# Modulation with plain f32 products in four column groups and 4 MB weight transfers

### What is the reference?

```python
s_l, s_c = jax.nn.silu(c), jax.nn.silu(c_ctx)
for i in range(DEPTH):          # DEPTH = 2
    m_l = jnp.split((s_l @ w_mod[i] + b_mod[i])[:, None, :], 6, axis=-1)
    m_c = jnp.split(s_c @ w_mod[i] + b_mod[i], 6, axis=-1)
    h = jnp.concatenate([modulate(rms_norm(x_c, g_pre_mix[i]), m_c[0], m_c[1]),
                         modulate(rms_norm(x_l, g_pre_mix[i]), m_l[0], m_l[1])], axis=1)
    proj = h @ w_in[i]
    ...  # three mixers, output projection, expert-choice MoE
```

### Which lines change?

The products are now plain f32, on 32 columns of weights of which two are silu(c) and the others zero. The eight row blocks go to the four column groups of TensorE in turn, so that each of four groups of 32 output partitions holds the sum of two blocks. ScalarE copies these partial sums to a tile, and a second product with a 0/1 selector of two columns joins the four groups; VectorE adds the joined rows to the bias. `w_mod` comes in six transfers of 4 MB (1024 columns). The semaphores now have fixed numbers, and the projecting part and the attention each end with a barrier that clears theirs. The selector (`cst[:, O_SEL:O_SEL + 2] = (p % 32) == arange(2)`) is part of the constants, and `g.silu` is a tile of `[P, KD, 32]`.

```diff
@@ -108,21 +110,22 @@
 
 
 
-    NCHUNK, SLOTS, W, HW, SPLITS = 6 * D // 512, 3, 512, 256, 3
+    NCHUNK, SLOTS, W, HW = 6, 3, D, 512
     with ExitStack() as stack:
         a = Scope(nc, stack)
 
-        fm, qkv = (v.rearrange("p a b -> p (a b)") for v in (g.fm[:, :, :], g.qkv[:, :, :]))
-        wm = [v.rearrange("p (k n) -> p k n", k=KD) for v in (fm[:, 0:KD * W], fm[:, KD * W:2 * KD * W], qkv[:, 0:KD * W])]
-        w_hi, w_lo = (a.sb("mod_w" + n, [P, SPLITS, KD, HW], F32R) for n in ("_hi", "_lo"))
+        fm = g.fm[:, :, :].rearrange("p a b -> p (a b)")
+        own = a.sb("mod_w", [P, SLOTS - 1, KD, W])
+        wm = [fm[:, 0:KD * W].rearrange("p (k n) -> p k n", k=KD)]
+        wm += [own[:, n, :, :] for n in range(SLOTS - 1)]
+        part = a.sb("mod_part", [P, 2, W])
         rows = a.sb("mod_rows_sb", [2, 6, D])
-        gains = a.sb("mod_gains", [2, 4, D])
+        gains = g.qkv[0:2, :, :].rearrange("p a b -> p (a b)")[:, 0:4 * D].rearrange("p (a b) -> p a b", a=4)
         rowsf = rows[:, :, :].rearrange("s a b -> s (a b)")
-        ps = a.ps("mod_ps", [2, 2, 512])
+        ps, sps = a.ps("mod_ps", [P, 2, W]), a.ps("mod_sps", [2, 2, W])
         w_loaded = [g.sem(f"mod_w_loaded{s}") for s in range(SLOTS)]
-        w_high, w_low = g.sem("mod_w_high"), g.sem("mod_w_low")
         rows_loaded = g.sem("mod_rows_loaded")
-        prod = g.sem("mod_product")
+        prod, kept, joined = g.sem("mod_product"), g.sem("mod_kept"), g.sem("mod_joined")
         biased = g.sem("mod_biased")
         folded = g.sem("mod_folded")
         stored = g.sem("mod_stored")
@@ -138,16 +141,15 @@
                 sync.dma_start(rowsf, at(g.b_mod, layer).partition_broadcast(2)).then_inc(rows_loaded, 16)
                 sync.dma_start(gains[:, :, :].rearrange("s a b -> s (a b)"),
                                at(g.gains, layer).partition_broadcast(2)).then_inc(rows_loaded, 16)
-                load(1, 1)
-                load(2, 2)
-                sync.wait_ge(g.stream_copied, 32)
-                for t in range(NT):
-                    sync.dma_start(j.x[:, t, :], g.stream[t * P:(t + 1) * P, :]).then_inc(j.x_loaded[t], 16)
-                with sync.Fori(1, NCHUNK // SLOTS) as i:
-                    for s in range(SLOTS):
-
-                        sync.wait_ge(w_low, (i - 1) * 2 * SLOTS + 2 * s + 2)
-                        load(i * SLOTS + s, s)
+                for s in range(1, SLOTS):
+                    load(s, s)
+                for s in range(SLOTS):
+                    sync.wait_ge(prod, 2 + s + 1)
+                    load(SLOTS + s, s)
+                    if s == 0:
+                        sync.wait_ge(g.stream_copied, 32)
+                        for t in range(NT):
+                            sync.dma_start(j.x[:, t, :], g.stream[t * P:(t + 1) * P, :]).then_inc(j.x_loaded[t], 16)
                 for c in range(PJ_RAW):
                     load_w_in(sync, g, j, layer, c)
                 sync.wait_ge(folded, 4)
@@ -156,65 +158,56 @@
 
             @block.scalar
             def _(act):
-                def body(i, last):
-                    for s in range(SLOTS):
-                        act.wait_ge(w_loaded[s], i * 16 + 16)
-                        for half in range(2):
-
-                            n = 2 * s + half
-                            act.wait_ge(prod, i * 2 * SLOTS + n + 1)
-                            act.activation(w_hi[:, n % SPLITS, :, :], wm[s][:, :, half * HW:half * HW + HW], ACT.Copy).then_inc(w_high, 1)
-                            if last:
-                                j.norm.square(act, n, lambda e, t: e.wait_ge(j.x_loaded[t], 16))
-
-                assert 2 * SLOTS == NT
-                with act.Fori(0, NCHUNK // SLOTS - 1) as i:
-                    body(i, False)
-                body(NCHUNK // SLOTS - 1, True)
+                for c in range(NCHUNK):
+                    act.wait_ge(prod, 2 + c + 1)
+                    if c >= 2:
+                        act.wait_ge(joined, c - 1)
+                    act.activation(part[:, c % 2, :], ps[:, c % 2, :], ACT.Copy).then_inc(kept, 1)
+                    if c >= NCHUNK - NT // 2:
+                        for t in range(2):
+                            j.norm.square(act, 2 * (c - NCHUNK + NT // 2) + t, lambda e, t: e.wait_ge(j.x_loaded[t], 16))
                 j.norm.sqrt(act)
 
             @block.tensor
             def _(pe):
-                pe.sem_inc(prod, SPLITS)
-                pe.sem_inc(biased, 2)
-                with pe.Fori(0, NCHUNK // SLOTS) as i:
-                    for n in range(2 * SLOTS):
-                        pe.wait_ge(w_low, i * 2 * SLOTS + n + 1)
-                        pe.wait_ge(biased, i * 2 * SLOTS + n + 1)
-                        for k in range(KD):
-                            for m, (c, wk) in enumerate(((g.silu_hi, w_hi), (g.silu_lo, w_hi), (g.silu_hi, w_lo))):
-                                mm = pe.matmul(ps[:, n % 2, 0:HW], c[:, k, :], wk[:, n % SPLITS, k, :],
-                                               start=(k == 0 and m == 0), stop=(k == KD - 1 and m == 2))
-                        mm.then_inc(prod, 1)
+                pe.sem_inc(prod, 2)
+
+                def join(c):
+
+                    pe.wait_ge(kept, c + 1)
+                    if c >= 2:
+                        pe.wait_ge(biased, c - 1)
+                    for h in range(0, W, HW):
+                        mm = pe.matmul(sps[:, c % 2, h:h + HW], g.cst[:, O_SEL:O_SEL + 2], part[:, c % 2, h:h + HW], start=True, stop=True)
+                    mm.then_inc(joined, 1)
+
+                for c in range(NCHUNK):
+                    s = c % SLOTS
+                    pe.wait_ge(w_loaded[s], 16 * (c // SLOTS + 1))
+                    if c >= 2:
+                        pe.wait_ge(kept, c - 1)
+                    for k in range(KD):
+                        quarter = slice(32 * (k % 4), 32 * (k % 4) + 32)
+                        for h in range(0, W, HW):
+                            mm = pe.matmul(ps[quarter, c % 2, h:h + HW], g.silu[:, k, :], wm[s][:, k, h:h + HW], start=(k < 4), stop=(k >= 4))
+                    mm.then_inc(prod, 1)
+                    if c:
+                        join(c - 1)
+                join(NCHUNK - 1)
 
             @block.vector
             def _(dve):
                 dve.wait_ge(rows_loaded, 32)
-                with dve.Fori(0, NCHUNK // SLOTS) as i:
-                    def low(n):
-                        s, half = n // 2, n % 2
-                        dve.wait_ge(w_high, i * 2 * SLOTS + n + 1)
-                        dve.tensor_tensor(w_lo[:, n % SPLITS, :, :], wm[s][:, :, half * HW:half * HW + HW],
-                                          w_hi[:, n % SPLITS, :, :].bitcast(F32), ALU.subtract).then_inc(w_low, 1)
-
-                    def bias(n):
-                        dve.wait_ge(prod, i * 2 * SLOTS + n + 1 + SPLITS)
-                        c = i * SLOTS * W + n * HW
-                        dve.tensor_tensor(rowsf[:, ds(c, HW)], ps[:, n % 2, 0:HW], rowsf[:, ds(c, HW)],
-                                          ALU.add).then_inc(biased, 1)
-
-                    low(0)
-                    for n in range(1, 2 * SLOTS):
-                        low(n)
-                        bias(n - 1)
-                    bias(2 * SLOTS - 1)
-                dve.wait_ge(biased, 2 + 2 * NCHUNK)
+                for c in range(NCHUNK):
+                    dve.wait_ge(joined, c + 1)
+                    dve.tensor_tensor(rowsf[:, c * W:c * W + W], sps[:, c % 2, :], rowsf[:, c * W:c * W + W],
+                                      ALU.add).then_inc(biased, 1)
+                dve.wait_ge(biased, NCHUNK)
 
                 for sec, gain, pre in ((1, 0, True), (2, 1, False), (4, 2, True), (5, 3, False)):
                     dve.scalar_tensor_tensor(rows[:, sec, :], rows[:, sec, :], 1.0 if pre else 0.0, gains[:, gain, :],
                                              ALU.add, ALU.mult).then_inc(folded, 1)
                 j.norm.roots(dve)
-
 
 
 
@@ -2194,24 +2187,22 @@
 
 
     def __init__(self, nc, stack):
-        self.nc, self.stack, self.nums = nc, stack, []
+        self.nc, self.stack, self.next_sem = nc, stack, FIRST_SEM
 
     def sem(self, name):
-        s = self.stack.enter_context(self.nc.semaphore(name))
-        self.nums.append(s.num)
+        s = self.stack.enter_context(self.nc.semaphore(name, num=self.next_sem))
+        self.next_sem += 1
         return s
 
     @contextmanager
     def semaphores(self):
 
-        outer, nums = self.stack, self.nums
+        outer, first = self.stack, self.next_sem
         with ExitStack() as stack:
-            self.stack, self.nums = stack, []
+            self.stack = stack
             yield
-            first, last = min(self.nums), max(self.nums)
-            assert last - first + 1 == len(self.nums)
-            self.nc.all_engine_barrier(sems_to_clear=range(first, last + 1))
-        self.stack, self.nums = outer, nums
```

(20 more changed lines are left out.)

### What did one profiled run look like?

How to read it: one execution, slowest core, us unless ns; L and a number is a source line. 1 busy time by engine, 2 the same in 40 slices (tenths; PEclk the granted TensorE clock), 3 DMA queues, 4 the chain that set the end, 5 groups by cost and what they waited for, 6 DMA issues and landing times. The chain is left out here.

```text
span 3360.4 us, 58401 instructions
## 1 busy us (share of the span) xinstructions
PE 2794.8 (83%) x23412; PEld 2247.4 (67%) x23412; DVE 2079.2 (62%) x2419; ACT 1434.7 (43%) x1547; POOL 526.2 (16%) x406
## 2 busy tenths in 40 slices
PE   5799899588866799999926899985886669999994
PEld 3599776388755577777614898773885557777773
DVE  4633554644353789989836433556454459998985
ACT  4311443222221577777625112442221337777773
POOL 0202000133212111211010210002222211121101
PEclk9899897698876899999968898996898769999997
DMA  9320000000124699999757210000002359999994
GB/s 332 126 72 20 23 0 0 4 1 0 69 83 194 249 379 382 383 383 385 282 213 254 88 44 23 1 1 4 1 0 69 139 221 372 385 381 383 387 380 140
DMA packets 132276, 575.58 MB, mean 171 GB/s; under 512 B 12396, under 2 KB 35692, under 8 KB 82668
## 3 DMA queue, kind: packets, MB, share of 16 engines
q1 hardware_dynamic: 124968, 548.46, 42.7%
q0 software_dynamic: 7168, 25.17, 3.2%
HBM read 537.84 MB, written 38.90 MB: 172 GB/s over the span
## 5 line engine op out<-in xcount | busy, mean ns | idle before, releaser
L1934 ACT ACTIVATE ff_w_hi<-ff_w_raw 128x2048 fp32r<-128x2048 f32 x376 | 720.0, 1917 | 309.9 <-PE ex_gp L1858 128.2
L1981 DVE TENSOR_TENSOR ff_w_lo<-ff_w_raw,ff_w_hi 128x2048 fp32r<-128x2048 f32 x376 | 835.4, 2282 | 13.9 <-ACT ff_w_hi L1934 13.9
L2003 POOL DMA_INDIRECT summed<-ex_ye,ex_sent x32 | 90.2, 2819 | 920.1 <-issue 683.8
L1852 PE MATMUL ex_up<-ff_w_hi,ex_xe_hi 128*96 128x512 f32 x512 | 203.1, 397 | 5.9 <-ACT ff_w_hi L1934 5.9
L186 PE MATMUL mod_ps<-mod_w_hi,silu_hi 128*2 128x256 f32 x384 | 111.2, 290 | 115.9 <-DVE mod_w_lo L197 114.9
L1852 PE MATMUL ex_gp<-ff_w_hi,ex_xe_hi 128*96 128x512 f32 x512 | 204.0, 398 | 3.3 <-DVE ex_xe_lo L2036 3.3
L1852 PE MATMUL ex_yp<-ff_w_hi,ex_hidT_hi 128*96 128x512 f32 x512 | 202.4, 395 | 3.7 <-DVE ex_hidT_lo L2036 3.7
L1853 PE MATMUL ex_yp<-ff_w_hi,ex_hidT_lo 128*96 128x512 f32 x512 | 202.6, 396 | 0.0
L1853 PE MATMUL ex_gp<-ff_w_hi,ex_xe_lo 128*96 128x512 f32 x512 | 202.4, 395 | 0.0
L1853 PE MATMUL ex_up<-ff_w_hi,ex_xe_lo 128*96 128x512 f32 x512 | 201.9, 394 | 0.0
L590 PE MATMUL pj_ps<-pj_w_hi,pj_hT_hi 128*128 128x256 f32 (+1 forms) x576 | 164.2, 285 | 3.4 <-DVE pj_w_lo L516 3.4
(11 more groups left out here) (317 smaller groups left out, 7062.8 us busy)
## 6 DMA issues: line engine op xcount, KB each, us to landing
ff_w_raw<-w_e_gate SPq DMA_DIRECT2D x128, 1024.0 KB, 6.8
ff_w_raw<-w_e_up SPq DMA_DIRECT2D x128, 1024.0 KB, 9.9
ff_w_raw<-w_e_down SPq DMA_DIRECT2D x128, 1024.0 KB, 8.5
fm<-w_mod SPq DMA_DIRECT2D x16, 2048.0 KB, 8.2
pj_w<-w_in SPq DMA_DIRECT2D x20, 1024.0 KB, 5.4
qkv<-w_mod SPq DMA_DIRECT2D x8, 2048.0 KB, 10.6
mo_w<-w_out SPq DMA_DIRECT2D x2, 4096.0 KB, 17.5
stream<-ff_h SPq DMA_DIRECT2D x16, 512.0 KB, 2.6
```

Of the source, the lines that this page charges most:

```text
L1852: pe.matmul(out[:, half, :], hi(2 * q + i), w_hi[:, i, cols], start=(q == 0 and i == 0), stop=False)
L1934: act.activation(f.w_hi[:, n % HI_SLOTS, :, :], f.w_raw[:, n % RAW_SLOTS, :, :], ACT.Copy).then_inc(s.hi, 1)
L1981: eng.tensor_tensor(f.w_lo[:, n % HI_SLOTS, :, :], f.w_raw[:, n % RAW_SLOTS, :, :], f.w_hi[:, n % HI_SLOTS, :, :].bitcast(F32), ALU.subtra ...
L2003: pool.indirect_dma_start(g.summed[:, :], bass.IndirectOffsetOnAxis(sent[:, u:u + 1], 0), ye[:, u, :], None, compute_op=ALU.add).then_inc( ...
```

### How long did it take before?

| what | value |
|---|---|
| median of 3 runs | 3364.59 us |
| the profiled execution: its time, its span | 3362.08 us, 3360.4 us |
| granted TensorE clock, mean | 0.884 of full speed |
| busy share: TensorE, VectorE, ScalarE, GpSimd | 83%, 62%, 43%, 16% |
| `mod_ps` products (three lines of 384) | 111.2, 111.0, 110.8 us busy |
| `fm<-w_mod`, 16 transfers of 2048 KB, issue to landing | 8.2 us median |
| `qkv<-w_mod`, 8 transfers of 2048 KB, issue to landing | 10.6 us median |
| first `w_mod` load of the first layer issued at | 5.92 us |
| last GpSimd add of layer 1, first load of layer 2 | ends 1726.48 us, issued 1736.86 us |

### What was predicted before the run?

The modulation was taken to be bound by weight transfers with holes; filling them and shortening the tail saves 24 us over two layers, four barriers give back 6, so 3347 us, range 3334 to 3361, with 0.88 for faster by over 0.2%.

### What happened to the run time?

New time over old: 1.0052, so slower.

The kernel takes 3382.52 us (median of 5 runs, 3381.85 to 3386.21) where the kernel before takes 3364.95 us on the same chip: a ratio of 1.0052, 95% interval 1.0039 to 1.0065. It is slower, by 0.5%. The profiled execution spans 3380.7 us, 20.3 us more than before, at a mean granted clock of 0.868 in place of 0.884.

A forecast was written before the change was run, and what follows sets the result against it.

The forecast's parts named there:

- The transfers would run without holes: Modulation: with 12 MB queued, some 32 MB at 390 GB/s put the last weights at 86 us, second layer about 1812 us.
- The column groups would overlap at least in pairs: Modulation products on TensorE: column groups overlap, so a chunk takes 7.7 us, not 13.7, under its transfer's 11 us.
- A plain f32 product of 512 columns would cost 0.85 us: Modulation on TensorE: 128-column products start every 0.21 to 0.24 us, so 512 columns cost about 0.85 us.
- A tail of 13.5 us behind the last landing, and 24 us saved in all: Modulation's end: products 7.7 us, two joins of 1.7, bias sum 1.3, some clock loss; ends about 99.5 and 1825.5 us.
- Four new barriers would cost 6 us: Four new barriers with clears, an estimated 1.5 us each, give back 6 us of the saving.
- The step that failed: Whole kernel: only the modulations' 24 us saved and the barriers' 6 us given back were priced, nothing for later stages.
- The way to the other side that I named: Modulation: groups don't overlap, products at 13.7 us a chunk outlast transfers, barriers leave 3371 us; 0.06 within 0.2%, 0.06 slower.

### Why was the prediction wrong?

I forecast 3347 us (3334 to 3361) and got 3382.5. The direction was wrong, although the modulation became shorter, and by more than I said.

**The transfers would run without holes: right but for a dip at the start.** A queue of 12 MB should put the last weights of the first layer at 86 us. The last chunk's products start at 85.6 us, and the transfers ran at 384 GB/s from 6 to 91 us, where they had run at 337 (from 6 to 100.5 us). For the second layer I had 28.3 MB land at 1812 us; at 390 GB/s from 1736.9 us that sum gives 1809.5. Its last products began 74.7 us after its first load.

**The column groups would overlap at least in pairs, 7.7 us a chunk in place of 13.7: right in kind, too high.** The 16 products of 512 columns of a chunk (one transfer of 4 MB), 32 records in the trace, take 5.0 to 5.9 us; a record takes 0.43 to 0.45 us where nothing overlaps (the eight of the joins take 3.60), so 32 in a row would take some 13.7, and they overlap 2.6 times in the 5.3 us of the last chunk. The Trainium skill, "TensorEngine Tiling (Array Packing)", section "Key Properties", says that different tiles can run products in parallel; the trace agrees.

**A plain f32 product of 512 columns would cost 0.85 us: right, but by luck.** I had taken it from nine products of 128 columns in 2.18 us, in the attention of the kernel before. Those nine are records, and a plain f32 product leaves two of them (the 192 products of the modulations are 384 records), so a product there costs twice what I read. But TensorE had half its clock there (the column ahead of the last two):

```profile
359.84:362.02 2.18, 2.18 (x13) 2.18 (x13) 0.63 (x2) 0.84 (x2) 0.00 (x0) 0.50 0.01 4
```

At full clock the two records of a product of 512 columns take 0.86 to 0.90 us. The two misreadings cancel.

**A tail of 13.5 us behind the last landing, and 24 us saved in all: mis-sized.** The tail is 9.9 us (from 85.6 us, where the last chunk's products start, to 95.5, where the last bias sum ends), and the two modulations are 17.6 and 14.9 us shorter, 32.5 in all.

**Four new barriers would cost 6 us: mis-sized.** The 1.5 us each was an estimate behind which no row stood. The kernel after is 18.2 us ahead of the kernel before at the start of the first projection and still 18.2 us at the gates of the recurrence, with two new barriers between them; in the second layer it is 7.1 and then 8.0 us ahead. A cost of the barriers is not visible.

**The step that failed: I added up the modulation and the barriers, and took it that the rest of the program would run as before.** It did not: the two recurrences took 56.7 us more (27.7 and 29.0), at equal work. That is the main cause of the measured outcome. The new code ahead of the recurrence has 132 more TensorE instructions (128 of them in the modulation), which moved the recurrence's loop of 1700 instructions from seven pieces of 16 KB to eight, and from then on its code was fetched again in every turn: 49 fetches in the first recurrence in place of 13, nine in a turn in place of none. It is shown from both sides. With 124 counter increments added, which move the loop into seven pieces and change nothing else of the work, the new kernel took 3331.2 us, 0.9904 of the kernel before (0.9879 to 0.9928). The old kernel with 132 of them, which move its loop into eight, took 3414.6 us, 1.0135 of itself (1.0109 to 1.0160). With the loop back in seven pieces the saving of the modulations arrives nearly whole: the kernel before less 32.5 us is 3332 us. That is just under the low end of my range, since I had priced the end of the modulation too high.

**How a fetch of some microseconds becomes 27 us a loop.** The loop's body is passed six times, the last time in a copy behind the loop. The wait ahead of a body to which the loop jumps back rises from 1.5 to about 4.7 us, 3.2 us for each of four returns, 12.8 us, and the idle time of the first loop rose by 12.1. The rest, 15.2 us of longer busy time, is the clock: it was 0.89 in the first loop of the kernel before and 0.83 in that of the kernel after, and 204.4 us busy times 0.89 over 0.83 are 219.2, where 219.5 were measured. Behind a wait of 4.7 us TensorE is granted half its speed, as windows of the kernel after show from the return at 697 us on (the column ahead of the last two):

```profile
697.00:702.00 5.00, 4.93 (x52) 4.96 (x54) 0.00 (x0) 0.00 (x0) 0.00 (x0) 0.50 0.03 7
702.00:712.00 10.00, 8.73 (x88) 7.95 (x86) 7.06 (x10) 1.79 (x3) 8.19 (x10) 0.50 0.00 0
712.00:725.00 13.00, 12.16 (x345) 11.41 (x343) 5.16 (x11) 5.01 (x12) 0.00 (x0) 0.94 0.02 4
```

where the kernel before, behind a wait of 1.5 us, keeps the full clock in the body that takes 35.6 us, and has 0.50 as well from 752 to 762 us, in one that takes 40.5:

```profile
711.20:716.00 4.80, 4.75 (x96) 4.77 (x96) 2.01 (x4) 0.00 (x0) 4.08 (x6) 1.00 0.00 0
716.00:726.00 10.00, 8.02 (x202) 7.21 (x201) 6.21 (x9) 4.38 (x10) 6.89 (x9) 1.00 0.00 0
...
752.00:762.00 10.00, 8.74 (x106) 7.95 (x103) 4.89 (x7) 2.88 (x6) 6.76 (x8) 0.50 0.00 0
```

So the clock falls in the kernel before too, in some bodies. That a wait for code costs clock beside it is seen within one execution of the new kernel with 176 increments, where the loop's end lies 26 instructions inside the eighth piece and only some returns wait for code. Two bodies in a row, the first behind a wait of 1.5 us, the second behind one of 4.9, have the same products, 30.4 against 36.1 us busy and a clock of 0.98 against 0.86:

```profile
2371.40:2410.40 39.00, 30.42 (x813) 28.50 (x813) 17.86 (x31) 9.15 (x20) 14.73 (x19) 0.98 0.00 1
2410.40:2453.50 43.10, 36.07 (x813) 33.82 (x813) 18.07 (x31) 9.26 (x20) 9.51 (x12) 0.86 0.01 3
```

The same shows at the returns of all seven kernels: the first two products of a body take 0.65 or 0.66 us behind a wait for code and 0.40 behind a wait of 1.5 us.

**The way to the other side that I named was another one.** It had the column groups not overlap and the modulation save nothing, with 3371 us. The groups overlapped; the loss lay in a stage that the change does not touch.

What stays open is the size of the loss for a given place. With 40 increments added to the new kernel the loop is in eight pieces too, and it took 3406.7 us, 1.0116 of the kernel before; a second wait of 1.4 to 2.0 us in each turn is seen there, behind the few instructions of the first piece. With 72 the loop is in seven and the kernel took 3347.5 us, 0.9935 of the kernel before against 0.9904 with 124; in the second layer three of the four bodies behind a return take 40.5 us or more and one 35.4, where with 124 two take 35.6. The kernel before has bodies of both lengths, and what chooses between them stays open.

### What carries over to other kernels?

A change to one stage moves the code of all later stages on that engine. When a later loop of TensorE is long (here 1700 instructions, 6.6 pieces of 16 KB), count its instructions and compare the instruction packets in the queue table and the "issue" waits at the loop's first line before judging the change; here 124 increments, run while TensorE waited for weights, turned 0.5% slower into 1% faster. A change should be priced by the difference at several points along the whole program, not by its own stage alone.

### What did the runs show of the hardware that I had not expected?

- Here a TensorE loop that touches seven pieces of 256 instructions is fetched once (three kernels, 98 to 100 packets of code each); one that touches eight is fetched again in each turn, nine packets a turn (49 against 13 in a recurrence). With its end 26 instructions inside the eighth piece it was fetched again in some turns only, and four runs spread over 40 us.
- A return to code that has to be fetched again has TensorE wait 4.6 to 5.2 us where the loop's own wait is 1.5 us, and the granted clock is 0.50 to 0.62 over the 15 us behind it.
- Plain f32 products on 32 columns of weights in four column groups overlap 2.6 times although two products in a row always go to the same group: 32 records of 0.43 us in 5.3 us.
- Transfers of 4 MB with 4 KB per row of `w_mod` run at about 410 GB/s while nothing interrupts them (the 2 MB transfers of the kernel before, with 2 KB per row, reach 402 GB/s from 30 to 40 us), in windows of the kernel after (GB/s are the last number, the granted clock the third from the end):

```profile
60.00:70.00 10.00, 4.44 (x24) 1.02 (x19) 1.21 (x1) 3.21 (x5) 0.00 (x0) 0.84 1.03 410
70.00:80.00 10.00, 4.67 (x29) 1.34 (x32) 0.00 (x0) 0.00 (x0) 0.00 (x0) 0.57 1.03 410
```
